# Attention score and value products of a head pair in another order on TensorE, and one more weight split on VectorE

**Trace summary.** The page is one execution under the profiler, slowest core; times in us unless marked ns, Lnnn a source line. Parts: engine busy times, 40 slices in busy tenths (PEclk is TensorE's granted clock), DMA queues, the critical chain, the costliest instruction groups (busy, mean ns, idle before and its releaser), DMA issues.

```text
span 1257.4 us, 19276 instructions
## 1 busy us (share of the span) xinstructions
PE 1221.6 (97%) x6021; PEld 1017.6 (81%) x6021; DVE 1018.8 (81%) x1167; ACT 860.9 (68%) x1042; POOL 4.3 (0%) x26
## 2 busy tenths in 40 slices
PE   6999999999999889999999999999999999999996
PEld 6997888887987768888888887887887887887885
DVE  5776555556656679999899999989989989989998
ACT  5335444445555657888787787877878878888876
POOL 1000000000000000000000000000000000000000
PEclk9999999999999979999999999999999999999999
DMA  7663655575520779999999999999999999999990
GB/s 232 215 225 110 204 188 190 177 277 189 183 86 1 236 248 345 355 342 353 364 334 357 366 335 352 369 347 336 361 355 333 364 359 332 358 361 331 362 325 35
DMA packets 267393, 351.75 MB, mean 280 GB/s; under 512 B 11812, under 2 KB 238180, under 8 KB 267364
## 3 DMA queue, kind: packets, MB, share of 16 engines
q1 hardware_dynamic: 267364, 351.38, 81.8%
HBM read 350.29 MB, written 1.05 MB: 279 GB/s over the span
## 4 chain that ended last, share of the span: by engine, by line
PE 89%; DVE 5%; issue 2%; ACT 2%; DMA 1%; DVEq 0%; ACTq 0%; SPq 0%
PE ps L1059 27%; PE ps L1061 27%; PE ps L1060 27%; DVE wlo L668 3%; PE ps L1155 2%; PE ps L1376 1%; ACT hT_hi L612 1%; PE ps L1390 1%; DMA raw<-in_a_w_in 1%; ACT whi L428 1%; PE ps L1408 1%; PE ps L1409 1%; PE ps L1356 0%; PE ps L1302 0%; PE ps L1287 0%
## 5 line engine op out<-in xcount | busy, mean ns | idle before, releaser
L668 DVE TENSOR_TENSOR wlo<-raw,whi 128x1024 fp32r<-128x1024 f32 x662 | 792.9, 1222 | 153.0 <-ACT whi L428 134.7
L428 ACT ACTIVATE whi<-raw 128x1024 fp32r<-128x1024 f32 x664 | 694.2, 1060 | 261.1 <-PE ps L1061 254.4
L1059 PE MATMUL ps<-whi,hT_hi 128*128 128x512 f32 x912 | 365.3, 401 | 3.7 <-DVE hT_lo L967 2.5
L1061 PE MATMUL ps<-whi,hT_lo 128*128 128x512 f32 x912 | 356.9, 391 | 0.0
L1060 PE MATMUL ps<-wlo,hT_hi 128*128 128x512 f32 x912 | 356.2, 391 | 0.0
L1059 PEld LDWEIGHTS ps<-whi,hT_hi 128*128 128x128 f32 x912 | 171.6, 188 | 40.3 <-issue 3.6
L1061 PEld LDWEIGHTS ps<-whi,hT_lo 128*128 128x128 f32 x912 | 171.6, 188 | 36.9
L1060 PEld LDWEIGHTS ps<-wlo,hT_hi 128*128 128x128 f32 x912 | 172.0, 189 | 33.2
L1059 PE MATMUL ps<-whi,actT_hi 128*128 128x512 f32 x440 | 175.5, 399 | 0.0
L1061 PE MATMUL ps<-whi,actT_lo 128*128 128x512 f32 x440 | 172.2, 391 | 0.0
L1060 PE MATMUL ps<-wlo,actT_hi 128*128 128x512 f32 x440 | 171.6, 390 | 0.0
(11 more groups left out here) (200 smaller groups left out, 875.5 us busy)
## 6 DMA issues: line engine op xcount, KB each, us to landing
raw<-in_moe_w_gu SPq DMA_DIRECT2D x358, 512.0 KB, 5.4
raw<-in_moe_w_down SPq DMA_DIRECT2D x176, 512.0 KB, 5.0
raw<-in_ffn_w_gu SPq DMA_DIRECT2D x44, 512.0 KB, 4.6
raw<-in_a_w_in SPq DMA_DIRECT2D x24, 512.0 KB, 4.7
raw<-in_ffn_w_down SPq DMA_DIRECT2D x22, 512.0 KB, 3.6
raw<-in_w_kv SPq DMA_DIRECT2D x16, 512.0 KB, 9.7
raw<-in_a_w_out SPq DMA_DIRECT2D x8, 512.0 KB, 9.3
raw<-in_b_w_q SPq DMA_DIRECT2D x8, 512.0 KB, 4.3
```

Source lines behind the costliest of these rows:

```text
L428: act.activation(whi[:, ring(at)], slot(s)[:, h * HALF:(h + 1) * HALF], ACT.Copy).then_inc(hi_done, 1)
L668: dve.tensor_tensor(wlo[:, ring(at)], slot(s)[:, h * HALF:(h + 1) * HALF], whi[:, ring(at)], ALU.subtract).then_inc(lo_done, 1)
L1059: pe.matmul(to, left[0], right[0], start=first, stop=False, skip_group_check=True)
L1061: return pe.matmul(to, left[1], right[0], start=False, stop=last, skip_group_check=True)
```

**Old kernel.**

| | before |
|---|---|
| median of 3 runs | 1261.01 us (1259.41 to 1262.46) |
| profiled execution, its own span | 1257.4 us |
| granted TensorE clock, mean | 0.990 |
| TensorE / VectorE / ScalarE busy | 97% / 81% / 68% of the span |
| attention, 357 to 414 us: TensorE / VectorE / ScalarE busy | 56.38 / 32.92 / 32.81 of 57 us |
| 414 to 440 us: TensorE busy, clock | 21.25 of 26 us, 0.93 |
| 440 to 470 us: TensorE busy, clock | 24.25 of 30 us, 0.77 |
| expert loop, 570 to 670 us: TensorE busy, DMA | 99.94 of 100 us, 351 GB/s |
| instructions of L428 (ScalarE) / L668 (VectorE) | 664 / 662 |
| value products of a pair at 386.15 us: to the next group | 386.96 us |

**Task.**

```python
def stick_breaking_attention(q, k, v):          # in blocks of 128 queries
    z = jnp.einsum('bqhd,bshd->bhqs', qb, kb) * scale
    causal = s_idx < t_idx
    log_1m_beta = jnp.where(causal, jax.nn.log_sigmoid(-z), 0.0)
    suffix = lax.cumsum(log_1m_beta, axis=3, reverse=True) - log_1m_beta
    attn = jnp.where(causal, jnp.exp(jax.nn.log_sigmoid(z) + suffix), 0.0)
    outs.append(jnp.einsum('bhqs,bshd->bqhd', attn.astype(vb.dtype), vb))
...
def moe_swiglu(h, w_router, w_gu, w_down):
    ...
    for e in range(N_EXPERTS):
        y = y + gates[:, e:e + 1].astype(h.dtype) * swiglu(h, w_gu[e], w_down[e])
```

**Change tried.** The three kinds of score matmuls are issued for both heads in turn (first kind for both heads, second for both, masks for both), the value products go over the heads within each key block, and VectorE splits one more expert unit (U_MOE + 1) ahead of the residual add. ScalarE's list is the same.

```diff
--- before.py
+++ after.py
@@ -901,6 +901,7 @@
             out_low(3)
             split(U_WO + 3)
             split(U_MOE)
+            split(U_MOE + 1)
             add_result(U_MOE - 1, 2, 0)
 
 
@@ -1281,15 +1282,17 @@
                     pe.wait_ge(rrow_done, 2)
                 elif c > 2:
                     pe.wait_ge(o_copied, c - 2)
+                rows = [slice(HD * h, HD * (h + 1)) for h in range(2)]
+                bank = [Z_BANK[c] + h for h in range(2)]
                 for h in range(2):
-                    rows = slice(HD * h, HD * (h + 1))
-                    bank = Z_BANK[c] + h
-                    pe.matmul(ps[:, bank, 0:SEQ], kT[rows, c, 0:P], qT[rows, c, 0:SEQ], start=True, stop=False,
+                    pe.matmul(ps[:, bank[h], 0:SEQ], kT[rows[h], c, 0:P], qT[rows[h], c, 0:SEQ], start=True, stop=False,
                               skip_group_check=True)
-                    pe.matmul(ps[:, bank, SEQ:SEQ + P], kT[rows, c, P:SEQ], qT[rows, c, P:SEQ], start=False,
+                for h in range(2):
+                    pe.matmul(ps[:, bank[h], SEQ:SEQ + P], kT[rows[h], c, P:SEQ], qT[rows[h], c, P:SEQ], start=False,
                               stop=False, skip_group_check=True)
-
-                    last = pe.matmul(ps[:, bank, :].rearrange("p (b n) -> p b n", b=4)[:, 0:4:2, :], ident_r,
+                for h in range(2):
+
+                    last = pe.matmul(ps[:, bank[h], :].rearrange("p (b n) -> p b n", b=4)[:, 0:4:2, :], ident_r,
                                      drop[:, :, :], start=False, stop=False, skip_group_check=True)
                 last.then_inc(z_done, 1)
 
@@ -1308,13 +1311,13 @@
             def weighted_values(c):
 
                 pe.wait_ge(p_done, c + 1)
-                for h in range(2):
-                    rows = slice(HD * h, HD * (h + 1))
-                    cols = slice((2 * c + h) * HD, (2 * c + h + 1) * HD)
-                    pe.matmul(ps[rows, Z_BANK[c], 0:SEQ], vtok[:, 0, cols], wpart[c % 2][:, h, 0:SEQ], start=True,
-                              stop=False, skip_group_check=True)
-                    last = pe.matmul(ps[rows, Z_BANK[c], P:SEQ], vtok[:, 1, cols], wpart[c % 2][:, h, SEQ:384],
-                                     start=False, stop=True, skip_group_check=True)
+                for b in range(2):
+                    for h in range(2):
+                        rows = slice(HD * h, HD * (h + 1))
+                        cols = slice((2 * c + h) * HD, (2 * c + h + 1) * HD)
+                        last = pe.matmul(ps[rows, Z_BANK[c], P * b:SEQ], vtok[:, b, cols],
+                                         wpart[c % 2][:, h, SEQ * b:SEQ + P * b], start=(b == 0), stop=(b == 1),
+                                         skip_group_check=True)
                 last.then_inc(o_done, 1)
 
             def out_rows(k, halves):
```

**Estimate beforehand.** TensorE was taken to bound the attention and the expert loop, with a chain through VectorE deciding between them. Scores, added split and loop count summed as 1261.0 - 4.0 + 2.4 - 2.2 = 1257.2 us, range 1254.0 to 1260.8.

**Effect.** About level: a run takes 0.42% less time than it did.

The changed kernel takes 1255.28 us (median of 5 runs, 1254.68 to 1256.53) where the kernel before takes 1260.81 (1259.41 to 1262.46, 5 runs). The ratio is 0.9958, 95% interval 0.9947 to 0.9969: 5.3 us faster, between 3.9 and 6.7. (The two medians by themselves lie 5.5 us apart.)

A forecast was written before the change was run, and what follows sets the result against it.

The forecast's parts named there:

- The heads overlap without the mask between them: Attention scores: both heads' 64-row products overlap in the array, some 1.25 us a pair instead of 2.27.
- Of the 8 us that TensorE saves, half arrives: Attention: 1.0 us saved for each of 8 pairs, of which 4 us arrive in the kernel's time.
- The value products bring nothing: Attention: a pair's value products already take only 0.8 us for eight passes, so their new order was given no gain.
- The added split delays the residual add: Ahead of the router: the second residual add moves from 428.2 to about 430.6, 2.4 us lost.
- The exact count in the loop: Expert loop: TensorE no longer waits for a later split than it needs, 2.2 us back over seven or eight items.
- The step: Start of an expert item on TensorE: 656.26 to 657.04 takes 0.78 instead of 0.46 us, counted as 0.3 an item.

**Why the prediction was right, and where it was short.**

The main cause of the measured 5.3 us (3.9 to 6.7) is that the score products of a pair's two heads now overlap in TensorE's array. The new orders alone, without the added split, made the kernel 4.7 us faster (2.8 to 6.4) and the attention 4.11 us shorter. The added split brings two more terms that nearly cancel: 2.35 us lost ahead of the router and 2.64 us won in the expert loop.

- **The heads overlap without the mask between them.** Forecast: a pair's scores in about 1.25 us. Measured: 1.29 us, after 2.32. What was in the way was the mask between the heads, a product over all 128 rows: with the products head by head as before and only the masks moved behind both, a pair still took 1.29 us. One mask took 0.31 us up to the next product and two in a row took 0.43, so the second adds 0.12. The Trainium skill, "TensorEngine Tiling (Array Packing)", section Key Properties, says that a change of the tiling mode drains the engine and that different tiles can load and multiply in parallel; the trace fits both, by the 2.32 us with a mask between the heads and the 1.29 without. Whether it is the height of the mask that matters or that it is a single pass among two-pass products, no run separates.
- **Of the 8 us that TensorE saves, half arrives.** Forecast: 3 us from pairs 0, 1 and 3, which stand ahead of long query products, nothing from pairs 2, 4 and 5, about 1 us from 6 and 7, so 4.0. Measured: 4.11. Counted from the first score product, the lead over before is 2.07 us at the scores of pair 3, 3.08 at the value products behind the last queries, 3.07 at the scores of pairs 5 and 6, 3.77 and 4.10 at the next two suffix sums. The rest turned into waits: 1.28 and 1.29 us for the PSUM bank that VectorE's copy frees, where it was 0.25 us each time before, and 1.01, 0.29 and 0.77 us for the split softplus, where there was no wait.
- **The value products bring nothing.** They took 0.81 us a pair before and 0.80 after, and with the old order put back alone the attention was 50.97 us again. Their 64-column halves overlapped already, with no full-width product between them.
- **The added split delays the residual add.** Forecast: 2.4 us. Measured: 2.35 us between the last value product and the second add. VectorE works in order, and the split needs ScalarE's high part, which needs a ring half that TensorE frees only in its last pass over the output projection: ScalarE began the second half's high part at 419.78 us, straight behind a wait for TensorE, and VectorE came to the add at 422.02. With the split moved behind the router the 2.33 us came back and the kernel took 1252.30 us, 3.0 less than the changed one by the medians.
- **The exact count in the loop.** Forecast: 2.2 us. Measured: 2.64 us, at 0.38 us an item over seven item boundaries; the first item gains nothing. VectorE counted 662 halves before where ScalarE made 664, so TensorE waited at each item's start for a half two further on: seven waits, 3.3 us in all, and none after. The step was mis-sized: I took 0.32 us from the two products at the boundary and rounded to 0.3; the distance from item to item fell from 98.60 to 98.23 us. With the weight loads alone put back to their later time the loop took 790.60 us, against 790.75 in the changed kernel and 793.39 before, so the earlier loads have no part in it.
- **The sum was short by 1.5 us.** The forecast of 1257.2 us stands against 1255.28; the change was sized at 3.8 us and measured at 5.3 (3.9 to 6.7). The terms of the stages give -4.11 + 2.35 - 2.64 = -4.40 us, inside the interval. What is left isn't settled: the split alone measured 2.6 us faster (1.4 to 3.9) where its two terms give 0.3, and about 1.1 us of that goes with a higher granted clock in its runs (an estimate from the times and clocks of 16 runs of the kernel before). What is known is that the stretch from the router to the loop, which no kernel here changed in its TensorE work, took between 19.91 and 22.26 us in eight profiled executions.

That spread goes with the granted clock, execution by execution:

| granted clock, 425 to 475 us | router to loop, us | executions |
|---|---|---|
| 0.86 | 19.91, 19.93, 20.15 | the kernel before with the added split alone; the changed kernel with later weight loads; the changed kernel with the scores head by head and both masks last |
| 0.83 | 20.94, 21.15 | the kernel before; the changed kernel with the value products head by head |
| 0.80 | 21.90, 22.21, 22.26 | the changed kernel; the same without the added split; the same with that split behind the router |

Where it falls can be seen at the router. In the changed kernel the 32 router products start at the lower of the two levels (1.2 GHz; granted 0.50 over 430.36 to 435.40 us), and in the kernel before they begin at the upper (2.4 GHz; granted 1.00 over 432.84 to 433.40 us) and fall after the first few; these are the first two and the last of the slow ones in the changed kernel, and the first fast one:

```profile
430.36 0.55 PE L1359 MATMUL ps<-hT_hi,rw_hi 128*128 128x256 f32 x1 [2.63 <-DVE hT_lo L700]
430.70 0.41 PE L1359 MATMUL ps<-hT_lo,rw_hi 128*128 128x256 f32 x1
...
435.40 0.37 PE L1359 MATMUL ps<-hT_lo,rw_lo 128*128 128x256 f32 x1
435.60 0.28 PE L1359 MATMUL ps<-hT_hi,rw_hi 128*128 128x256 f32 x1
```

and of the kernel before:

```profile
432.84 0.36 PE L1356 MATMUL ps<-hT_hi,rw_hi 128*128 128x256 f32 x1 [2.63 <-DVE hT_lo L700]
...
433.50 0.37 PE L1356 MATMUL ps<-hT_lo,rw_hi 128*128 128x256 f32 x1
433.67 0.42 PE L1356 MATMUL ps<-hT_hi,rw_lo 128*128 128x256 f32 x1
```

The router's products took 6.86 us in the one and 6.04 in the other. The same instructions can go either way: three kernels that have the same ones there as the changed kernel took 6.02, 5.96 and 6.03 us. With one profile of each kernel, whether the place of the residual add shifts these odds is not shown; the five kernels with the added split ahead of the residual add took 19.91 to 21.90 us from router to loop and the three others 20.94 to 22.26.

**What to carry to other kernels.**

Products of 64 rows on disjoint halves of the array overlapped here by themselves in either order, as long as no full-height product was issued between them (1.29 us a pair against 2.32); put shared full-height products behind the group, and expect only the part of the saving that the other engines' chain lets through. A split, copy or other preparation that waits for a late event doesn't belong ahead of work that an in-order engine could start now. And count the semaphore increments of a producer against the instructions of the page: two increments too few showed here only as a short wait at every item, and hid that one unit's low part was never formed.

**What the runs showed of the hardware that wasn't expected.**

- The trace has TensorE starting products in another order than the program's where their halves of the array are free: with head 0's two products issued ahead of head 1's, all four passes of the first kind had started within 0.33 us and the second kind began at 0.53 us, and a pair took 1.29 us in either order.
- The attention stage repeats to 0.02 us over the six profiled executions with the masks behind both heads (50.95 to 50.97 us), while the stage from the router to the loop, in which TensorE idles between short bursts, varies by 2.3 us (19.91 to 22.26), in step with a granted clock of 0.86 to 0.80. The clock was also lowered once in the midst of a fully busy stretch (0.85 over 356.5 to 368.0 us in the kernel with the added split alone, TensorE busy 11.50 of 11.50 us), and the attention took 1.5 us longer.
